# The eight last modulation slabs of attention, two per step in steps 24 to 27

**Profile.** The page is one execution under the profiler, slowest core; times in us unless marked ns, Lnnn a source line. Parts: engine busy times, 40 slices in busy tenths (PEclk is TensorE's granted clock), DMA queues, the critical chain, the costliest instruction groups (busy, mean ns, idle before and its releaser), DMA issues.

```text
span 2598.4 us, 39537 instructions
## 1 busy us (share of the span) xinstructions
PE 2455.7 (95%) x13332; PEld 2071.2 (80%) x13332; DVE 1951.1 (75%) x2320; ACT 1167.8 (45%) x1595; POOL 0.2 (0%) x4
## 2 busy tenths in 40 slices
PE   6879988888999999999998999999899999999998
PEld 2248867677888888888887888888788888888887
DVE  6767777687988877877887889878896565555665
ACT  2334256534444444444445444434534444444444
POOL 0000000000000000000000000000000000000000
PEclk9979998898999999999998999999899999999998
DMA  8857865486998888888786655646696665655653
GB/s 311 310 198 243 273 203 168 148 281 223 328 310 279 285 284 282 282 273 278 270 272 236 228 203 190 235 168 228 235 350 199 186 188 189 188 186 188 190 188 121
DMA packets 441210, 610.37 MB, mean 235 GB/s; under 512 B 18875, under 2 KB 383644, under 8 KB 439068
## 3 DMA queue, kind: packets, MB, share of 16 engines
q1 hardware_dynamic: 439676, 599.98, 69.2%
q10 hardware_dynamic: 1440, 9.18, 1.0%
HBM read 596.50 MB, written 10.49 MB: 234 GB/s over the span
## 4 chain that ended last, share of the span: by engine, by line
PE 74%; DVE 10%; ACT 6%; issue 5%; DMA 4%; SPq 1%; DVEq 0%; ACTq 0%
PE ps L369 42%; PE ps L378 22%; DMA raw<-in_mlp_w 3%; DVE w_lo L454 2%; PE ps L1356 2%; PE ps L1124 2%; DVE acc L466 2%; ACT w_hi L450 2%; ACT hm L885 1%; PE ps L1346 1%; DVE sm L1786 1%; DMA raw<-in_attn_w_out 1%; PE ps L1160 1%; PE ps L1141 1%; PE ps L440 1%
## 5 line engine op out<-in xcount | busy, mean ns | idle before, releaser
L450 ACT ACTIVATE w_hi<-raw 128x1024 fp32r<-128x1024 f32 x720 | 760.5, 1060 | 1062.6 <-PE ps L378 835.6
L454 DVE TENSOR_TENSOR w_lo<-raw,w_hi 128x1024 fp32r<-128x1024 f32 x720 | 877.8, 1223 | 463.2 <-ACT w_hi L450 459.4
L369 PE MATMUL ps<-lat,w_hi 128*128 128x512 f32 x3136 | 817.4, 400 | 36.3 <-ACT w_hi L450 12.7
L369 PEld LDWEIGHTS ps<-lat,w_hi 128*128 128x128 f32 x3136 | 574.7, 191 | 146.5 <-issue 25.1
L369 PE MATMUL ps<-alt,w_hi 128*128 128x512 f32 x2624 | 675.4, 396 | 14.2 <-DVE alt L1773 6.0
L369 PEld LDWEIGHTS ps<-alt,w_hi 128*128 128x128 f32 x2624 | 476.5, 190 | 101.2 <-issue 6.4
L378 PEld LDWEIGHTS ps<-lat,w_lo 128*128 128x128 f32 x3136 | 434.4, 192 | 31.5 <-DVE w_lo L454 0.5
L378 PE MATMUL ps<-lat,w_lo 128*128 128x256 f32 x3136 | 446.5, 284 | 0.0
L466 DVE SCALAR_TENSOR_TENSOR acc<-slab,silu,acc 128x1024 f32<-128x1024 f32 x300 | 379.3, 1280 | 10.6 <-DMA slab<-in_mod_w 9.1
L378 PEld LDWEIGHTS ps<-alt,w_lo 128*128 128x128 f32 x2624 | 363.7, 192 | 26.7 <-DVE w_lo L454 1.0
L378 PE MATMUL ps<-alt,w_lo 128*128 128x256 f32 x2624 | 374.3, 283 | 0.6 <-DVE w_lo L454 0.6
(11 more groups left out here) (191 smaller groups left out, 1495.6 us busy)
## 6 DMA issues: line engine op xcount, KB each, us to landing
raw<-in_mlp_w SPq DMA_DIRECT2D x512, 512.0 KB, 3.7
slab<-in_mod_w SPq DMA_DIRECT2D x352, 512.0 KB, 6.0
raw<-in_hy_w_in SPq DMA_DIRECT2D x96, 512.0 KB, 4.2
raw<-in_attn_w_in SPq DMA_DIRECT2D x48, 512.0 KB, 4.5
raw<-in_mod_w SPq DMA_DIRECT2D x32, 512.0 KB, 6.7
raw<-in_attn_w_out SPq DMA_DIRECT2D x32, 512.0 KB, 4.6
raw<-in_hy_w_out SPq DMA_DIRECT2D x32, 512.0 KB, 5.8
spec_dram<-spec ACTq DMA_DIRECT2D x8, 1024.0 KB, 7.0
```

The source lines that it names most:

```text
L369: e.matmul(ps[:, bank, :], w_hi[:, n % RING, kk, fb * P:(fb + 1) * P], t[:, kb, :], start=(kb == 0), stop=False)
L450: e.activation(w_hi[:, n % RING], raw[:, n % RING], ACT.Copy).then_inc(hi_ready, 1)
L454: e.tensor_tensor(w_lo[:, n % RING], raw[:, n % RING], w_hi[:, n % RING].bitcast(F32), ALU.subtract).then_inc(split_ready, 1)
```

**Timings so far.**

- time, median of 3: 2602.88 us
- profiled execution: 2601.12 us, its span 2598.4 us
- TensorE (PE) busy: 2455.7 us, 95%
- VectorE (DVE) busy: 1951.1 us, 75%
- ScalarE (ACT) busy: 1167.8 us, 45%
- slab updates on VectorE, L466: 300 of 1280 ns
- chain that ended last: PE 74%, DVE 10%, ACT 6%, DMA 4%

**Task.**

```
c_act = jax.nn.silu(c)
for i in range(DEPTH):
    mod = (c_act @ mod_w[i] + mod_b[i])[:, None, :]          # mod_w[i]: 2048 x 12288
    sh1, sc1, g1, sh2, sc2, g2 = jnp.split(mod, N_MOD, axis=-1)
    h_lat = modulate(rms_norm(x, norm_mix_g[i]), sh1, sc1)
    ...                                                      # attention (i = 0) or Hyena (i = 1)
    x = x + g1 * y_lat
    x = x + g2 * sq_relu_mlp(modulate(rms_norm(x, norm_mlp_g[i]), sh2, sc2), mlp_w1[i], mlp_w2[i])
...
# inside attention, per head and block of 128 queries
p = jax.nn.softmax(scores)                                   # 512 keys: latent and context
o = p @ v
y_lat = jnp.concatenate([o_a, o_b], axis=2).reshape(b, s, Q_WIDTH) @ w_out
```

**Change tried.** In steps 24 to 27 two slabs are taken per step, and in steps 28 to 31 none. The same function serves the queue of loads and VectorE, so the loads' order moves with it: slabs 24 and 25 are issued behind unit 28, and so on up to 30 and 31 behind unit 31. The slabs, their order and their arithmetic stay the same.

```diff
         def slab_step(e, fn, s_):
-            fn(e, SL_ATT, s_ // 8, s_ % 8, 1)
+            for n in ([s_] if s_ < 24 else [2 * s_ - 24, 2 * s_ - 23] if s_ < 28 else []):
+                fn(e, SL_ATT, n // 8, n % 8, 1)
```

**Forecast.** The prediction took attention to be bound by a loop between VectorE and ScalarE, not TensorE; 3.63 us for added slabs less 2.48 us at the closing made 1.15 us more, forecast 2604.0 us, range 2600.6 to 2607.4 us.

**After the run.** The kernel needs nearly the same time, 0.33% more.

The change made the kernel slower: 2608.43 us (median of 10 runs, 2606.71 to 2615.84) against 2602.72 us (10 runs, 2596.66 to 2606.97), a ratio of 1.0033 with a 95% interval of 1.0024 to 1.0042, or 6 to 11 us. The profiled execution took 2608.24 us, its span 2605.6 us.

The account below looks back on a forecast made before the run.

Parts of the forecast that it names:

- Three added slabs: Attention steps 24 to 26, VectorE late: each second slab delays the next exponential by 1.21 us, 3.63 us in all; step 27 free.
- The closing matmuls: End of attention, step 32: with all slabs used by step 27, they start right behind TensorE's transposes, saving 2.48 us.
- The balance of the two: Whole change: 3.63 us for added slabs less 2.48 us at the closing, so 1.15 us more.
- The loads have room: Queue of loads: a slab takes about 6 us to land and each buffer is free at least that long ahead.
- the strongest way to the other side: Steps 24 to 26: waits hide the added slabs as in step 27, leaving only the 2.48 us saving, about 2600.4 us.
- the further risk: Longer idle stretches of TensorE at 478 us lower its clock and delay splits of steps 28 and 29 by a few us.

**Why the prediction was wrong.**

The main cause of the measured loss is a wait that the change put into the queue of loads. This queue also issues small copies: for each pair of heads four copies of 64 KB hold the queries with blocks of partitions swapped, and VectorE needs them to rotate the queries. The change moves the loads of slabs forward together with VectorE's work, so that the loads of slabs 30 and 31 stand ahead of the copies of the last pair of heads, and these loads can't be issued before VectorE has freed their buffers in step 25. The copies were issued from 484.61 us on instead of 471.77, and VectorE sat idle for 8.50 us in step 26 until they had landed (and for 1.62 us in step 22, for the pair before). With only the loads put back to one slab per unit, and VectorE's pairs of slabs kept, the kernel took 2601.91 us against 2600.97 before; with the change whole but the copies issued ahead of the slabs, 2599.19; and with only the copies of the last pair issued one slab later in the kernel before, 2606.11.

Point by point:

- Three added slabs were to cost 1.21 us each, in steps 24 to 26, where VectorE is the late engine, and none in step 27. Right: 1.19 us each, and none.
- The closing matmuls were to start right behind the transposes, 2.48 us less. Right: the wait is gone in the trace.
- The balance of the two was given as 1.15 us. Right as far as it goes: with VectorE's pairs of slabs kept and the loads issued as before the change, the closing starts 0.94 us later than before.
- "The loads have room" is the step that failed: it put the cost of the moved loads at nothing, and they cost 10.12 us of waiting (8.50 and 1.62). It asked only whether a slab lands before VectorE needs it, and for slabs that holds: VectorE waits for none in steps 21 to 32. It did not ask what stands behind a slab's load in the same queue. In the change each load's wait for a buffer also holds up four copies of 64 KB that have nothing to do with slabs. In the kernel before, these copies had landed about 3 us ahead of the rotation (the last issued at 473.6, 3.6 us at most to land, the rotation at 480.20). The change issued the last one 12.9 us later, counted from step 21, and it landed 2.8 us more slowly behind 1.5 MB of loads, while the rotation itself moved by 4.2 us: 12.9 + 2.8 - 3.0 - 4.2 = 8.5. The same sum holds for the kernel before with only these copies issued one slab later: 7.5 us later, 0.4 us more slowly to land, less the 3.0 us in hand, make the 4.9 us of waiting that were measured.
- That the waits in steps 24 to 26 hide the added slabs was named as the strongest way to the other side. They did not: each added slab cost 1.19 us there.
- A lower clock of TensorE, delaying the splits of steps 28 and 29, was named as the further risk. It did not set the time: VectorE waits for ScalarE in those steps longer only by the slab time that was freed (2.41 us where it was 1.21 us behind a slab of 1.28), and from one split to the next it is 5.10 us, where it was 5.09.

The Trainium skill, "DMA: Bandwidth & Descriptors", section "Anatomy of one DMA — SWDGE (gpsimd) path", says that DMA engines do not wait on semaphores and that any such wait happens on the issuing sequencer before dispatch. The traces agree, for copies issued from SyncE's queue: it issues nothing from 475.79 to 482.51, until VectorE has finished its first slab of step 25, and the copies, which wait for no slab, follow only behind the held loads, at 484.61.

By the closing the change had lost 11.3 us in one trace and 11.4 us in another. The ratios of 1.0033 (10 executions) and 1.0053 (5 more, run apart), about 8.6 and 13.8 us, lie on both sides of it. Executions of this kernel differ by about 10 us among themselves. Between the two traces, whose times differ by 1.5 us, the closing's matmuls differ by 2.6 us and the MLP's first stage by 2.3; what makes the rest of the spread is not shown.

**What to carry to other kernels.**

Where several streams share one queue of loads, write down for each load what it waits for, and for each later entry who waits for it: moving a load whose buffer is freed late ahead of an independent transfer delays that transfer, even if every moved load still lands in time. The delay costs what exceeds the time that the transfer had in hand, here 3 us. A function that places both the loads and the work for them moves both, and the loads' place has to be judged by what stands behind it. When work is packed into fewer steps, keep the loads' old order or put the transfers that don't depend on it first; both brought the kernel back to its old time.

**What the runs showed of the hardware.**

The 32 matmuls of one column that close the slabs took 6.96 us before and 6.37 us after the change in one execution, and 3.81 us in another execution of the same kernel. The view by stretches (stretch, length, busy time of the engines, granted clock, share and rate of DMA), first the change, then the change's second trace:

```profile
515.90:522.10 6.20, 6.20 (x34) 6.20 (x33) 1.88 (x8) 3.14 (x7) 0.00 (x0) 0.54 0.73 240
```

```profile
518.89:522.60 3.71, 3.71 (x35) 3.71 (x33) 1.87 (x8) 2.42 (x6) 0.00 (x0) 0.95 0.60 167
```

The granted clock was 0.54 in one (near 1.2 GHz) and 0.95 in the other (near 2.4 GHz), although TensorE had done the same work ahead of both, a head's matmuls, 1.58 us idle, four transposes, at a granted clock of 1.00 in the last 3.5 us. So these 32 matmuls differed by some 2.6 us between two executions, which is more than the 1.15 us by which the prediction had the kernel slower.
